# A two-layer decoder trunk: first stage by 128-row tiles, DMA turns for four of them, and three moves further on

### What does this kernel compute?

```python
def reference(x, ...):
    for layer in range(2):
        h = rms_norm(x, ln_pre)
        o = even_mixer(h, ...) if layer % 2 == 0 else odd_mixer(h, ...)
        x = x + rms_norm(o, ln_post)
    return x

def even_mixer(h, w_in, pool_w, pool_scale, w_out):
    q, k, v, u, g = split(h @ w_in)         # 1024 each, g 2048
    a = stick_breaking_attention(q, k, v)   # 8 heads of 128, strictly causal
    po = multiscale_pool(u, pool_w, pool_scale)   # 4 groups of 256, windows 2, 4, 8, 16
    return (concat(a, po) * silu(g)) @ w_out

def odd_mixer(h, ...):
    hc, bc, cc, ga, gb, g = split(h @ w_in)
    c_out = bc * conv3(cc * hc)
    d = silu(layer_norm(conv31(ga * sigmoid(gb)) + dconv_b))
    return (concat(c_out, d) * silu(g)) @ w_out
```

### What does the change do?

The last four tiles (n 12 to 15) are turned by DMA instead of PE and DVE, into `R0` directly. The first gate projections of tokens behind the first group go tile by tile: 64 matmuls of 128 columns for one tile, instead of 64 of 512 for a group of four. The group of the first four tiles starts before tile 4 is turned. The weights `wg[0]` are loaded behind x tile 2; ACT takes one of two halves of three tiles. Four `u` projections go between the last value products, and each `pl` comes three pairs behind its `u` instead of one. The `glu` pair (1, 3) goes ahead of (0, 0). The last output tile has its squares and the product with the norm's weight formed as its banks fill, the scale and sum in one operation. Loads of `w1ct[1]` and `xr1` are issued earlier. The bank tables follow the new order.

```diff
@@ -84,13 +84,18 @@
 
+O0_RING = 2
 STEPS = attention_steps()
 POOL_ORDER = [(pas, tg, gi) for pas in range(2) for tg in (3, 2, 1, 0) for gi in ((3, 0), (2, 1))[pas]]
+POOL_PAIRS = [(gi, tg) for pas, tg, gi in POOL_ORDER]
 POOL_CHUNKS = [(gi, cc, tg) for pas, tg, gi in POOL_ORDER for cc in range(2)]
 CHUNK_AT = {key: m for m, key in enumerate(POOL_CHUNKS)}
+EARLY_U = [("u", gi, cc, 3) for gi in (3, 0) for cc in range(2)]
+POOL_LATE = 3
 GLU_BANKS = ((4, 5), (0, 1), (2, 3))
 GS_OF = (0, 1, 2, 0, 1, 2, 0, 1)
+XN_OF = (0, 1) * 6 + (2, 3, 4, 5)
 ORDER1 = list(range(8, 16)) + list(range(8))
...
@@ -479,24 +491,42 @@
             T.wait_ge(id_set, 1)
-            for n in range(16):
+            def turn(n):
                 T.wait_ge(xn_done, n + 1)
                 turn_tile(("tr", n), xn[n % 2])
-                if 4 <= n < 8:
-                    p = n - 4
-                    T.wait_ge(wg0_in[p], 16)
-                    if p == 0:
-                        wait_turned(("tr", 3))
-                    for cc in range(4):
-                        proj(("g", 0, cc, 3), wg[0], cc * 128, R0, 3, range(4 * p, 4 * p + 4))
-                if n >= 8:
-                    cc, tg = n % 4, 4 - n // 4
-                    if cc == 0:
-                        wait_turned(("tr", n - 1))
-                    proj(("g", 0, cc, tg), wg[0], cc * 128, R0, tg)
-            wait_turned(("tr", 15))
-            for cc in range(4):
-                proj(("g", 0, cc, 0), wg[0], cc * 128, R0, 0)
+
+            def gate_tile(n):
+                tg, q = 3 - n // 4, 3 - n % 4
+                if n < 12:
+                    wait_turned(("tr", n))
+                else:
+                    T.wait_ge(h0_in[n % 2], 16 * ((n - 10) // 2))
+                i0 = (15 - n) * 128
+                for cc in range(4):
+                    if n < 8 and cc == 2:
+                        turn(n + 1)
+                    b, f, d = FL["g", 0, cc, tg]
+                    if n % 4 == 0 and d > 1:
+                        T.wait_ge(drained[b], d - 1)
+                    for dc in range(16):
+                        ins = T.matmul(banks[b][:, q * 128:(q + 1) * 128], lhsT=wg[0][:, dc, cc * 128:(cc + 1) * 128],
+                                       rhs=R0[:, dc, i0:i0 + 128], start=(dc == 0), stop=(dc == 15))
+                    if n % 4 == 3:
+                        ins.then_inc(full[b], 1)
+
+            for n in range(4):
+                turn(n)
+            wait_turned(("tr", 3))
+            for p in range(4):
+                T.wait_ge(wg0_in[p], 16)
+                for cc in range(4):
+                    if p == 3 and cc == 2:
+                        turn(4)
+                    proj(("g", 0, cc, 3), wg[0], cc * 128, R0, 3, range(4 * p, 4 * p + 4))
+            for n in range(4, 16):
+                if 8 <= n < 11:
+                    turn(n + 1)
+                gate_tile(n)
             for p in range(4):
...
@@ -576,6 +606,11 @@
                     piece(u)
+                if N_STEPS <= t < N_STEPS + 4:
+                    kind, gi, cc, tg = EARLY_U[t - N_STEPS]
+                    if cc == 0:
+                        T.wait_ge(wu_in[gi], 64)
+                    proj(("u", gi, cc, tg), wu[gi], cc * 128, R0, tg)
                 if t >= LV:
...
@@ -593,15 +628,14 @@
 
-            late = None
-            for pas, tg, gi in POOL_ORDER:
-                if tg == 3:
-                    T.wait_ge(wu_in[gi], 64 if gi in (3, 0) else 16)
+            for k, (gi, tg) in enumerate(POOL_PAIRS):
+                if tg == 3 and gi in (2, 1):
+                    T.wait_ge(wu_in[gi], 16)
                 for cc in range(2):
-                    proj(("u", gi, cc, tg), wu[gi], cc * 128, R0, tg)
-                if late:
-                    pool_lin(*late)
-                late = (gi, tg)
+                    if ("u", gi, cc, tg) not in EARLY_U:
+                        proj(("u", gi, cc, tg), wu[gi], cc * 128, R0, tg)
+                if k >= POOL_LATE:
+                    pool_lin(*POOL_PAIRS[k - POOL_LATE])
 
...
@@ -632,10 +666,10 @@
                     ins.then_inc(full[b], 1)
-                    if n == 0 and dg == 1:
-                        pool_lin(*late)
-            for tg in (3, 2, 1, 0):
-                glu(0, tg)
+                    if n == 0 and dg >= 4 - POOL_LATE:
+                        pool_lin(*POOL_PAIRS[12 + dg])
+            for c, tg in ((0, 3), (0, 2), (0, 1), (1, 3), (0, 0)):
+                glu(c, tg)
 
...
@@ -721,16 +756,11 @@
             A.activation(out=stat[:, 127:128], in_=epsc[:, 0:1], func=AF.Sqrt)
-            for q in (1, 3):
-                evict(("gpre", q), gpre[:, q * 512:(q + 1) * 512], AF.Copy)
-
             def square(n):
                     A.wait_ge(sq_done, n)
-                else:
-                    A.wait_ge(id_set, 1)
                 A.activation(out=sqd[:], in_=xt[n % 7][:], func=AF.Square, accum_out=stat[:, i:i + 1]).then_inc(sq_done, 1)
...
@@ -740,14 +770,27 @@
             square(0)
-            for n in range(16):
-                if n + 1 < 16 and n != 3:
-                    square(n + 1)
-                if n in (8, 12):
-                    for cc in range(4):
-                        gate(0, cc, 5 - n // 4)
-                if n == 3:
-                    square(n + 1)
+            for q in (1, 3):
+                evict(("gpre", q), gpre[:, q * 512:(q + 1) * 512], AF.Copy)
+            def turned_half(n):
+                b, f, d = FL["tr", n, 1]
+                A.wait_ge(full[b], f)
+                A.activation(out=R0[:, 8:16, (15 - n) * 128:(16 - n) * 128],
+                             in_=banks[b].bitcast(BF16).rearrange("p (a b) -> p a b", a=8),
+                             func=AF.Copy).then_inc(drained[b], 1)
+
+            for n in range(1, 7):
+                square(n)
+            for cc in range(4):
+                gate(0, cc, 3)
+            for n in range(5, 8):
+                turned_half(n)
+                square(n + 2)
+            square(10)
+            for cc in range(4):
+                gate(0, cc, 2)
+            for n in range(11, 16):
+                square(n)
             for tg in (1, 0):
...
@@ -915,6 +958,27 @@
                 s4, rs = 32 + 4 * (n % 4), 64 + 2 * (n % 4)
+                if n == 15:
+                    for dg in range(4):
+                        b, f, d = FL["o1", n, dg]
+                        if dg == 3:
+                            A.wait_ge(psum_done, 16)
+                            A.activation(out=stat[:, rs:rs + 1], in_=stat[:, rs:rs + 1], func=AF.Identity, scale=1.0 / D,
+                                         bias=epsc[:, 0:1]).then_inc(pbias_done, 1)
+                        A.wait_ge(full[b], f)
+                        if dg >= 2:
+                            A.wait_ge(psq_done, 4 * n + dg - 1)
+                        A.activation(out=sqe[dg % 2][:], in_=banks[b], func=AF.Square,
+                                     accum_out=stat[:, s4 + dg:s4 + dg + 1]).then_inc(psq_done, 1)
+                    A.wait_ge(psq_done, 64)
+                    A.wait_ge(pbias_done, 1)
+                    A.activation(out=stat[:, rs + 1:rs + 2], in_=stat[:, s4 + 3:s4 + 4], func=AF.Sqrt, scale=1.0 / D,
+                                 bias=stat[:, rs:rs + 1]).then_inc(pstd_done, 1)
+                    A.wait_ge(ptmp_done, 1)
+                    A.wait_ge(prcp_done, 16)
+                    A.activation(out=tmp1[0][:], in_=tmp1[0][:], func=AF.Copy,
+                                 scale=stat[:, rs + 1:rs + 2]).then_inc(pscl_done, 1)
+                    continue
                 for dg in range(4):
...
@@ -962,11 +1026,13 @@
             for n in range(16):
-                if n + 1 < 16 and n != 3:
+                if n + 1 < 16 and not 3 <= n < 8:
                     normed(n + 1)
-                evict_half(("tr", n), 0, R0, 15 - n)
-                evict_half(("tr", n), 1, R0, 15 - n)
-                if n == 3:
+                if n < 12:
+                    evict_half(("tr", n), 0, R0, 15 - n)
+                    if not 5 <= n < 8:
+                        evict_half(("tr", n), 1, R0, 15 - n)
+                if 3 <= n < 8:
                     normed(n + 1)
...
@@ -1225,25 +1292,33 @@
                     V.wait_ge(gp1_in, 16)
-                if n < 15:
-                    for dg in range(4):
-                        b, f, d = FL["o1", n, dg]
-                        if dg >= 2:
-                            V.wait_ge(padd_done, 4 * n + dg - 1)
-                        V.scalar_tensor_tensor(out=tmp1[dg % 2][:], in0=banks[b], scalar=stat[:, rs:rs + 1],
-                                               in1=gp1[:, dg * 512:(dg + 1) * 512], op0=MUL,
-                                               op1=MUL).then_inc(drained[b], 1)
-                    continue
-                V.wait_ge(xr1_io[n % 3], 32 * (n // 3) + 16)
                 for dg in range(4):
                     b, f, d = FL["o1", n, dg]
```

(130 more changed lines are left out.)

17 lines of the change are left out of this document (8 added, 9 removed).

### Where does the old version spend its time?

The page is one execution under the profiler, slowest core; times in us unless marked ns, Lnnn a source line. Parts: engine busy times, 40 slices in busy tenths (PEclk is TensorE's granted clock), DMA queues, the critical chain, the costliest instruction groups (busy, mean ns, idle before and its releaser), DMA issues.

```text
span 2143.6 us, 32391 instructions; the slowest of 8 cores (2135.0 to 2143.6 us)
## 1 busy us (share of the span) xinstructions
PE 2097.3 (98%) x10960; PEld 1022.0 (48%) x10960; DVE 994.2 (46%) x1190; ACT 637.2 (30%) x1298; POOL 605.9 (28%) x651
## 2 busy tenths in 40 slices
PE   5999999999999999999999999999999999999998
PEld 3544455555555444444445555544444444444443
DVE  5500177787777678444434433556323332322222
ACT  4511255555454311233322222443000000012221
POOL 0000066666666501233323433400000000003333
PEclk9999999999999999999999999999999999999999
DMA  9441176766667527777764334574422223364444
GB/s 274 122 69 30 16 104 102 101 103 100 96 99 106 80 40 133 152 199 197 196 172 118 93 84 118 105 197 150 79 40 40 40 40 54 67 116 157 150 146 157
DMA packets 228946, 238.14 MB, mean 111 GB/s; under 512 B 177073, under 2 KB 204209, under 8 KB 213041
## 3 DMA queue, kind: packets, MB, share of 16 engines
q1 hardware_dynamic: 205650, 164.25, 29.1%
q0 software_dynamic: 23136, 71.83, 21.4%
HBM read 215.58 MB, written 50.33 MB: 124 GB/s over the span
## 4 chain that ended last, share of the span: by engine, by line
PE 91%; DMA 4%; SPq 1%; POOL 1%; DVE 1%; issue 1%; ACT 1%; POOLq 0%; DVEq 0%; ACTq 0%
PE ps L453 62%; PE ps L632 10%; PE ps L711 10%; DMA ATt<-At 2%; PE ps L565 2%; PE ps L535 2%; PE ps L652 2%; POOL At L1293 1%; SPq L1485 1%; PE ps L592 1%; DMA wg<-w0g 1%; PE ps L465 1%; DMA xq<-x 1%; PE ps L544 0%; DVE Cr L993 0%
## 5 line engine op out<-in xcount | busy, mean ns | idle before, releaser
L453 PE MATMUL ps<-R,w1s 128*128 128x512 bf16 x2048 | 442.2, 379 | 0.0
L453 PE MATMUL ps<-R,wh 128*128 128x512 bf16 x1536 | 378.0, 380 | 0.0
L1293 POOL TENSOR_TENSOR At<-Cr 128x512 bf16<-128x512 f32 (+3 forms) x320 | 288.4, 912 | 272.3 <-DVE Cr L993 227.8
L453 PE MATMUL ps<-R,wg 128*128 128x512 bf16 x1536 | 338.0, 380 | 0.0
L453 PEld LDWEIGHTS ps<-R,w1s 128*128 128x128 bf16 x2048 | 200.4, 98 | 241.6
L453 PEld LDWEIGHTS ps<-R,wg 128*128 128x128 bf16 x1536 | 149.4, 98 | 175.4 <-issue 1.4
L453 PE MATMUL ps<-R,w1c 128*128 128x512 bf16 x1024 | 224.3, 379 | 1.5 <-DMA R<-xn 1.5
L993 DVE TENSOR_TENSOR_SCAN Cr<-ps,Cr,msk 128x512 f32<-128x512 f32 (+2 forms) x192 | 207.9, 1083 | 34.5 <-ACT ps L785 15.4
L453 PEld LDWEIGHTS ps<-R,wh 128*128 128x128 bf16 x1536 | 146.2, 98 | 136.9 <-issue 0.5
L785 ACT ACTIVATE ps<-ps 128x512 f32<-128x512 f32 (+3 forms) x320 | 165.2, 521 | 151.5 <-PE ps L535 150.7
L993 DVE TENSOR_TENSOR_SCAN Cr<-ps,msk 128x512 f32<-128x512 f32 (+3 forms) x128 | 143.1, 1119 | 103.6 <-ACT ps L785 86.2
(11 more groups left out here) (130 smaller groups left out, 1809.6 us busy)
## 6 DMA issues: line engine op xcount, KB each, us to landing
xr<-x SPq DMA_DIRECT2D x16, 1024.0 KB, 7.9
x1s<-xr SPq DMA_DIRECT2D x16, 1024.0 KB, 4.7
w1s<-w1s POOLq DMA_DIRECT2D x8, 2048.0 KB, 15.3
xr<-x1s SPq DMA_DIRECT2D x16, 1024.0 KB, 6.7
out<-xr SPq DMA_DIRECT2D x15, 1024.0 KB, 4.7
wh<-w0h POOLq DMA_DIRECT2D x32, 384.0 KB, 5.7
xt<-x SPq DMA_DIRECT2D x8, 1024.0 KB, 14.9
xq<-x SPq DMA_DIRECT2D x8, 1024.0 KB, 16.3
```

Of the source, the lines that this page charges most:

```text
L453: ins = T.matmul(banks[b], lhsT=w[:, dc, c0:c0 + 128], rhs=src[:, dc, tg * 512:(tg + 1) * 512], start=(dc == 0), stop=(dc == 15))
L1293: G.tensor_tensor(out=At[t % 5][:, 0:n], in0=C[:, 512 * c:512 * c + n], in1=C[:, 512 * c + 1:512 * c + 1 + n], op=SUB).then_inc(sub_done, 1)
```

### What were the times without the change?

| | us |
|---|---|
| median of 3 runs | 2146.88 |
| lowest, highest | 2143.65, 2526.62 |
| profiled execution | 2144.68 |
| its span on the slowest core | 2143.6 |
| PE busy in that span | 2097.3 (98%) |
| DVE, ACT, POOL busy | 994.2, 637.2, 605.9 |
| spans of the 8 cores | 2135.0 to 2143.6 |

### What did the forecast say?

PE, busy 2097.3 of 2143.6 us, was taken to bound the kernel. First stage 4, last value products 3, glu swap 1.5 and tail 3 summed to 11.5 us; 11 were taken off, giving 2136 us, range 2126 to 2150.

### Did it help?

About level: a run takes 0.19% more time than it did.

The changed kernel takes 2150.68 us in the median of 20 runs, the kernel before beside it 2145.97 us. The ratio is 1.0019, with a 95% interval from 1.0011 to 1.0028: a small loss, where 2136 us had been forecast. Medians here are over all runs, and ratios leave out those, in every kernel, in which the cores of one die ran at a lower clock and took some per cent longer. The profiled execution's span is 2149.5 us on its slowest core.

The account below looks back on a forecast made before the run.

Parts of the forecast that it names:

- four gains: Whole kernel: first stage 4 us, last value products 3, glu swap 1.5 and tail 3, summing to 11.5 us.
- The sign: Whole kernel: forecast faster, at 2136 us; chances 0.02 for faster by over 2%, 0.95 within 2%, 0.03 slower.
- the earlier loads of weights and residual: Loads issued earlier: nobody on PE waited for them, so they add nothing to the sum.
- The swapped pair: Glu swap at layer 1: takes out the 1.5 us that PE waited for the turned tiles.
- Pooling projections among the last value products: Last value products: PE's waits there are filled and the slow start behind them goes, a gain of 3 us.
- The two waits of 1 us and the slow start: Last value products: PE waits of 0.98 and 1.09 us are filled, and the slow start behind them goes.
- First stage: First projections: an earlier start and fewer turns against more matmul work on PE, a gain of about 4 us.
- The start: First group's projections: start at 30 us instead of 39.76, 9.5 earlier, without the wait for tile 4's turn.
- narrow matmuls: First stage: 768 of 128 columns at 0.066 us replace 192 of 512 at 0.22, costing 8.4 us more.
- strongest way to the other side: First stage: each narrow matmul waits 0.10 us for its weight load, costing 25 us more; kernel 2161 us.
- PE still has no gap: First stage, from the earlier start on: PE never idles, as x tiles land faster than they are used.
- Tail: Last output tile: multiplies made while banks fill; last vector operation ends near 2138.3 instead of 2141.3, a gain of 3 us.

### Why was the prediction wrong?

The prediction summed four gains to 11.5 us, took 11 off and forecast 2136 us, between 2126 and 2150; measured were 2150.7 us, 0.2% more than before. The sign was wrong. Three parts of the change cost time: an early weight load, a swapped pair of projections, and pooling projections set among the last value products.

**The main cause: an earlier weight load that was taken for harmless.** The prediction said that the earlier loads of weights and residual were waited for by nobody on PE. The load of `w1ct[1]`, the second block of the weights `w1c` of layer 1, 1 MB, was moved from behind the last output tile of layer 0 to its start, 0.6 us ahead of the load of the last x tile. Nobody waits for those weights, but the x tile beside them landed in 16.0 us instead of 7.8, and the DMA turn of the tile before took 11.1 us instead of 3.0. PE then waited 6.5 us for a bank of the last tile, and ran its next matmuls 0.43 us apart instead of 0.22, at a granted clock of 0.70 and 0.62 in two stretches of 5 us. With that load alone put back the kernel took 2142.1 us instead of 2150.7 (0.10% less than the kernel before instead of 0.19% more), and the stretch of the first twelve `w1c` projections went from 48.7 to 41.5 us: 7.2 us. The step that failed is this term, put at nothing because nobody waits for the weights themselves. The Trainium skill's page "Trainium Kernel Development and Optimization", section Key Constraints, states that DMAs issued from SP and from GpSimd run on the same 16 engines and interleave; these runs agree, as the x load issued from SP landed in 7.1 to 7.8 us with the GpSimd load out of its way, and in 14.7 to 16.0 beside it.

**The swapped pair: a gain of 1.5 us was forecast, and it lost about 5.** Projections of a gated unit come in pairs, one pair for each chunk and token group, and three pairs share six banks. The change set the pair of chunk 1 and group 3, (1, 3), ahead of (0, 0), so that PE need not wait for the last turned tiles. That wait of 1.5 us did go, and with the weight load put back that was worth 0.9 us; with the load early the last turn was short, and the old order had no such wait either. But one of the two banks of (1, 3), the one that DVE empties, stays full until DVE may overwrite `dt`, which is when the store of chunk 0 has landed, 10 to 12 us after its issue. One pair fewer was left for PE before it needs that bank again, and it waited 4.4 us. With the old order alone put back the 13th and 14th `w1c` projections took 9.5 us instead of 14.2; with both the order and the load put back the kernel took 2138.6 us, 0.31% less than the kernel before. The step that failed is that only the wait that goes was read, and not how long the banks of the work put in its place stay full.

**Pooling projections among the last value products: 3 us were forecast, and this part cost 4.6.** The two waits of 1 us and the slow start went, as said. But each early projection holds PE for 3.6 us, and the last value product started at 749.5 us instead of 745.5, though head 6 of attention had begun 7 us earlier. POOL clears the pooling buffers only behind that, and DVE, which is busy 4.3 to 4.5 of every 5 us between 765 and 780 us, started no earlier than before. PE's lead of 11 us shrank to 4.5 in a wait of 3.9 us for DVE and the low clock behind it (granted 0.77 and 0.89 in the two stretches of 5 us from 775 on). With this part alone put back (no early projections, and each small linear one pair behind instead of three) DVE started 8.6 us earlier, the stretch from head 6 to layer 1 took 482.3 us instead of 486.9, and the kernel took 2146.9 us. The step that failed is that a gap filled on PE was counted as time won, in a stage whose pace DVE sets.

**First stage: 4 us were forecast, and 2.3 came, with two wrong terms in the sum.** The start was right (9.5 us earlier forecast, 11.0 measured). The narrow matmuls are cheaper than taken: 64 of 128 columns start 3.6 us apart, with 0.056 us for each and not 0.066, a figure that had the end of the last matmul, 0.22 us, divided among sixteen. So 768 of them cost 43 us, 1.5 us more than 192 wide ones at 0.216, and not 8.4 us more; the 0.10 us each that the prediction named as its strongest way to the other side did not come. The Trainium skill's page "TensorE: Matmul & The Clock Gate", section "Wait — 56ns, not 53.3ns?", states 55.6 ns from start to start at 128 columns and 215.7 at 512 when warm, and this trace agrees, with 0.056 and 0.216 us. What ate the gain was the claim that PE still has no gap: it idled for 5.0 to 7.4 us, by core. Of that 2.3 to 6.4 us went to the first tile turned by DMA, whose turn was issued at 78.55 us on the slowest core, with x tiles and `wg[1]` still loading, and landed only at 88.7; most of the rest is in gaps for which the profile shows no cause. So of 11 us at the start 2.3 were left at the end of the stage. The same first stage had 3.3 to 4.0 us left in the traces of the five kernels with parts put back, so the size is not known better than that, and where it comes near the forecast that is luck: two errors cancel.

**Tail: 3 us were forecast, and 2.5 came.** Multiplying while the banks of the last tile fill brought the end from 10.4 to 7.9 us behind the last weights. That step held in mechanism and size. So did the claim on the earlier loads of the residual `xr1`: from the 17th `w1c` projection to the last weights it takes 975.8 us in both kernels.

**Not foreseen: attention.** Between the first scores and head 6 it takes 346.8 us instead of 351.5, though nothing in its program was changed; the five kernels with parts put back have a gain of 2.9 to 5.4 us there. PE's waits for POOL's `At` account for about that much: 1.1 to 7.2 us a core before (median 4.6), at most 2.6 after (median 0.65). Why POOL is in time more often stays open.

In sum, by stretches of the median core: -2.5 to the first scores, -4.7 in attention, +2.7 in pooling, +2.4 in the output projection of layer 0 (1.7 of them work that the change moved there, two `pl` pairs at 0.86 us), +5.4 and +4.6 at `w1c`, 0 in the 985 us behind, and -2.5 in the tail: +5.4. With load, pair and pooling put back the kernel takes 2134.7 us, ratio 0.9963. That this lies near the forecast of 2136 us is a coincidence: it is another kernel, some 5 us of its gain come from attention, which the prediction left out, and of the five terms of the sum (first stage, value products, pair, tail, and loads at nothing) only the tail came out in both sign and size.

### What carries over to other kernels?

A load that nobody waits for still has a price when it is issued beside one that gates a bank: look at what else is in flight in the microseconds behind its new place, and at the time from issue to landing of those transfers. Before moving work ahead to fill an idle PE, ask which buffers and banks it holds and until when, and whether the work that it pushes back releases the engine that sets the pace of the next stage. Here a PE that got ahead of that engine gave its lead back in one wait, and paid a slow clock behind it.

### What did the runs show of the hardware?

Single waits of 3.9 to 6.5 us each cost more than themselves: on the slowest core the 4.4 us wait for `dt` made a stretch of 9.5 us into one of 15.8. Behind the 6.5 us wait the granted clock is 0.70 and 0.62 in two stretches of 5 us (part of each at 1.2 GHz, the rest at 2.4), and the weight loads are 0.43 us apart before they return to 0.22:

```profile
1104.47 0.15 PEld L465 LDWEIGHTS ps<-R,w1c 128*128 128x128 bf16 x1 [0.27 <-issue]
1104.90 0.15 PEld L465 LDWEIGHTS ps<-R,w1c 128*128 128x128 bf16 x1 [0.28 <-issue]
1105.33 0.15 PEld L465 LDWEIGHTS ps<-R,w1c 128*128 128x128 bf16 x1 [0.28 <-issue]
```

The DMA turns of the last two tiles of layer 0, over the cores of the kernel before and the changed one, took 1.6 to 3.3 us on the queue with no weight load beside them, 5.6 to 7.4 us beside the weight load, and 9.8 to 11.1 us beside the weight load and the load of an x tile, 1 MB each. And a stream of matmuls of 128 columns, each with weights of its own, ran at 0.056 us each at a granted clock of 1.00 (2.4 GHz), about a quarter of the 0.216 us of 512 columns, so cutting a group of four tiles into single ones cost PE next to nothing.
